# On VectorE, the front stages of each u unit before the unit's four dot products

## The edit

VectorE alone goes through a list of its own, made from `PROGRAM`. For every u unit the front stages that stand behind it, up to the next u or v unit, are put in front of its dots, and a `coef` (the product of gelu and gates of the tile before) in front of those. The dots come in two halves of two, one directly behind the other. TensorE, ScalarE, GpSimd and the DMA queues keep their orders, and every instruction keeps its operands and its waits.

```diff
+def for_vector():
+    out, moved = [], set()
+    for p, item in enumerate(PROGRAM):
+        if item[0] == "u":
+            e = p + 1
+            while e < len(PROGRAM) and PROGRAM[e][0] not in ("u", "v"):
+                e += 1
+            early = [x for x in PROGRAM[p + 1:e] if x[0] == "front"]
+            early = [x for x in PROGRAM[p + 1:e] if x[0] == "coef"] + early
+            out += [x + (0,) for x in early] + [item + (0,), item + (1,)]
+            moved = set(early)
+        elif item in moved:
+            continue
+        else:
+            out.append(item + (0,))
+    return out
...
-            for kind, a, b in PROGRAM:
+            for kind, a, b, part_of in for_vector():
                 if kind == "front":
                     front(a, b)
                 elif kind == "u":
                     if b == 0:
                         dve.wait_ge(hn_loaded, a + 1)
-                    for j in range(QN):
+                    for j in range(2 * part_of, 2 * part_of + 2):
```

## The program it belongs to

```python
def hybrid_mixer(hn, ...):          # attention + retention, then two gates and w_out
    ...
def peer_ffn(hn, w_query, sub_keys_1, sub_keys_2, expert_u, expert_v):
    q = (hf @ w_query).reshape(T, PEER_HEADS, 2, PEER_HALF)
    s1 = jnp.einsum('thc,kc->thk', q[:, :, 0], sub_keys_1)
    s2 = jnp.einsum('thc,kc->thk', q[:, :, 1], sub_keys_2)
    v1, i1 = lax.top_k(s1, 16); v2, i2 = lax.top_k(s2, 16)
    ...                                          # 16 best of the 256 sums
    def block_fn(args):                          # 128 tokens
        xb, ib, gb = args
        u = expert_u[ib]
        a = jnp.einsum('td,thkd->thk', xb, u)    # the dots
        coef = gb * jax.nn.gelu(a, approximate=False)
        vv = expert_v[ib]
        return jnp.einsum('thk,thkd->td', coef, vv)
```

## Where the time went without the edit

| | before |
|---|---|
| median of 3 runs (lowest to highest) | 3596.55 us (3595.25 to 3598.35) |
| the profiled execution: its own time / its span | 3596.75 us / 3594.4 us |
| busy: TensorE / VectorE / ScalarE / GpSimd | 62% / 55% / 10% / 54% |
| moved by DMA | 1279.01 MB, mean 356 GB/s |
| VectorE dots (L1275), 1024 of them | 1225.0 us busy, 1219 ns each |
| VectorE idle ahead of the dots | 818.7 us, of it 789.0 us put down to the gather of a u row |
| GpSimd gathers (L506), u and v, 1024 each | 972.3 and 976.0 us busy |
| DMA's share of the chain that ended last | 30%, of it 23% rows of v and 7% rows of u |

### One profiled run, no edit

One profiled execution on the slowest core, in us unless ns is written; L12 is line 12 of the kernel. 1 busy time (PEld: TensorE's weight loads), 2 busy tenths in 40 slices (PEclk: granted clock), 3 DMA queues, 4 the chain that ended last, 5 costly groups with the idle time before them and its releaser, 6 DMA issues.

```text
span 3594.4 us, 27569 instructions
## 1 busy us (share of the span) xinstructions
PE 2225.6 (62%) x8762; PEld 982.4 (27%) x8762; DVE 1991.6 (55%) x4736; ACT 351.2 (10%) x756; POOL 1954.5 (54%) x2064
## 2 busy tenths in 40 slices
PE   7998777956676687555676687555433333333354
PEld 4545534433232232222332332232100000000011
DVE  2213787665687864454587764454788644444300
ACT  1211122110101210000011210000001000000000
POOL 0001222236556565566656665567777777777775
PEclk9999987987788798767788898876655655555678
DMA  4244765779999999999999999999999999999998
GB/s 164 94 144 170 288 230 200 270 300 407 395 386 397 359 405 405 408 407 409 393 382 405 357 405 405 408 407 410 409 405 404 405 407 405 410 407 409 407 410 347
DMA packets 390047, 1279.01 MB, mean 356 GB/s; under 512 B 35280, under 2 KB 40400, under 8 KB 389904
## 3 DMA queue, kind: packets, MB, share of 16 engines
q0 software_dynamic: 295376, 1075.19, 75.9%
q1 hardware_dynamic: 88912, 181.61, 13.9%
q10 hardware_dynamic: 5616, 20.45, 1.4%
HBM read 1264.53 MB, written 12.58 MB: 355 GB/s over the span
## 4 chain that ended last, share of the span: by engine, by line
PE 31%; DMA 30%; POOL 15%; DVE 14%; issue 8%; ACT 1%; DVEq 0%; POOLq 0%; ACTq 0%; SPq 0%
DMA rows<-in_peer_v,indexT 23%; PE work L520 16%; POOL rows L506 15%; PE vsum L721 9%; DMA rows<-in_peer_u,index_of 7%; DVE rows L1275 5%; PE work L685 3%; PE work L514 1%; DVE arena L950 1%; DVE top_i L948 0%; DVE top_i L954 0%; DVE arena L1088 0%; ACT arena L759 0%; PE work L697 0%; DVE pick_i L948 0%
## 5 line engine op out<-in xcount | busy, mean ns | idle before, releaser
L1275 DVE CUSTOM_DVE_ANT_0 rows<-rows,hn_now 128x1024 f32<-128x1024 f32 x1024 | 1225.0, 1219 | 818.7 <-DMA rows<-in_peer_u,index_of 789.0
L506 POOL DMA_INDIRECT rows<-in_peer_u,index_of x1024 | 972.3, 950 | 1291.4 <-PE vsum L721 409.1
L721 PE MATMUL vsum<-rows,zcoef 128*32 128x512 f32 x4096 | 774.1, 894 | 1035.9 <-DMA rows<-in_peer_v,indexT 1034.4
L506 POOL DMA_INDIRECT rows<-in_peer_v,indexT x1024 | 976.0, 953 | 327.7 <-issue 292.0
L520 PE MATMUL work<-arena 128*128 128x512 f32 (+1 forms) x2176 | 964.4, 600 | 47.4 <-DVEq L1072 18.3
L721 PEld LDWEIGHTS vsum<-rows,zcoef 128*32 128x32 f32 x4096 | 153.9, 141 | 1557.1 <-issue 1552.2
L520 PEld LDWEIGHTS work<-arena 128*128 128x128 f32 x2176 | 419.2, 197 | 580.6 <-issue 549.5
L759 ACT ACTIVATE arena<-work 128x512 f32<-128x512 f32 (+1 forms) x256 | 150.3, 587 | 1469.6 <-PE work L520 515.6
L685 PE MATMUL work<-arena 128*128 128x256 f32 x1024 | 245.8, 401 | 9.7 <-issue 8.9
L685 PEld LDWEIGHTS work<-arena 128*128 128x128 f32 x1024 | 205.3, 204 | 66.9 <-issue 36.4
L514 PE MATMUL work<-const,arena 128*128 128x128 f32 x488 | 89.8, 346 | 204.0 <-DVE arena L1097 64.3
(11 more groups left out here) (137 smaller groups left out, 1207.2 us busy)
## 6 DMA issues: line engine op xcount, KB each, us to landing
arena<-in_w_in SPq DMA_DIRECT2D x44, 2048.0 KB, 13.0
arena<-in_peer_w_query SPq DMA_DIRECT2D x16, 2048.0 KB, 19.7
arena<-in_w_ret_branch SPq DMA_DIRECT2D x8, 2048.0 KB, 15.2
arena<-in_w_out SPq DMA_DIRECT2D x8, 2048.0 KB, 16.0
rows<-in_peer_u,index_of POOLq DMA_INDIRECT x1024, 9.0
rows<-in_peer_v,indexT POOLq DMA_INDIRECT x1024, 9.2
arena<-in_x SPq DMA_DIRECT2D x16, 512.0 KB, 19.7
arena<-in_w_att_branch SPq DMA_DIRECT2D x4, 2048.0 KB, 12.0
```

Of the source, the lines that this page charges most:

```text
L506: pool.indirect_dma_start(rows[:, n % RING], None, table, bass.IndirectOffsetOnAxis(ap=places, axis=0),).then_inc(row_landed[n % RING], 16)
L721: last = pe.matmul(vsum[half][32 * j:32 * j + 32, :], zcoef[:, j, i % 8], rows[:, n % RING, half * CW:(half + 1) * CW], start=(i == 0), st ...
L1275: dve.tensor_tensor_reduce(out=rows[:, n % RING], in0=rows[:, n % RING], in1=hn_now[:], scale=1.0, scalar=0.0, op0=ALU.mult, op1=ALU.add, ...
```

## A guess before measuring

The prediction took the DMA engines to bound the kernel from about 850 us on, and the engines each other in the u-only stretch before; 3596.6 - 6.9 = about 3590 us, range 3562 to 3630.

## On the chip

The edit cost 1.2% of the run time.

The change makes the kernel slower: 3640.18 us (median of 4 runs, 3634.2 to 3646.62) against 3597.45 us, a ratio of 1.0122 (95% interval 1.0109 to 1.0135), or about 43 us. The profiled execution took 3634.2 us, with a span of 3632.1 us. The bytes (1279.01 MB) and the busy times of all engines are those of before within 10 us.

What follows compares the result with a forecast made beforehand.

Steps and rivals of the forecast that it cites:

- From 850 us on the DMA engines bound it: From about 850 us to the end: DMA engines bind; VectorE's order changes nothing if buffers come free; its dots wait 368.9 us.
- A delay of a few us per unit is absorbed: DMA-bound stretch: stages before dots free u buffers later by the stage, a few us per unit, at no cost.
- 6.9 us come back at the first u unit: u-only stretch, after the first head's gates: the next head's top fills VectorE's idle time, 6.9 us saved.
- The strongest way to be slower: Groups 2 and 3: 10 units each lose 2.5 us to TensorE stages holding dots, about 3640 us; slower had chance 0.30.

## Review

### Why the prediction was wrong

**The main cause.** The change made the kernel 43 us slower (3640.18 for 3597.45 us). The 43 us come from front stages that VectorE reached before their TensorE part was ready. The change put each stage ahead of the u unit's dots on VectorE alone, while on TensorE it still stood behind the previous v unit. VectorE's waits for TensorE and ScalarE inside stages rose from 102.7 to 309.0 us at the eight lines that carry them (900 to 2400 us), the rows that had landed meanwhile kept their buffers, and GpSimd's waits for a free buffer rose from 344.8 to 389.9 us. The rate of the DMA engines fell from 390 to 376 GB/s between 900 and 1400 us. With TensorE's front stages put one v unit earlier as well, the kernel took 3596.54 us, a ratio of 1.0002 (0.9992 to 1.0011) to the kernel before, with VectorE's order unchanged.

**"From 850 us on the DMA engines bound it, and moving work on VectorE changes nothing as long as buffers come free in time."** Right in the main, and the condition is what failed. In the stretches with the stages of groups 2 and 3 (900 to 1400 and 1700 to 2200 us) the kernel before moved 390 GB/s, less than the 408 GB/s it moved between them; with the change buffers came free too late there, and it moved 376 and 379 GB/s.

**"A delay of a few us per unit is absorbed."** This is the step that failed, and it put the time at about 3590 us, at most 3630. It judged the delay by the length of the stage, as if the stage were VectorE's work alone. For VectorE's own work it holds: with only top, pick and index in front, which put the end of a dot 16.3 us behind its gather's issue instead of 14.8, the kernel took 3600.63 us, a ratio of 1.0009 (0.9999 to 1.0019). It doesn't hold for stages shared with TensorE, whose price is the wait and not the work: with the whole change that mean was 20.1 us, and GpSimd's longest wait for a dot rose from 3.0 to 14.3 us. With TensorE's stages one v unit earlier as well it was 15.3 us, and the loss was gone. The means are over the u units from 900 to 1560 us. The wait list of the kernel before showed few such waits, 102.7 us at those eight lines, only because VectorE spent the time on the dots first.

**"6.9 us come back at the first u unit."** The step was right about the start and wrong about what follows. VectorE began the second head's top at 344.85 instead of 356.84 us, but two stages later it needs ScalarE's exp, and that stands in ScalarE's order behind twelve copies for the query and key stages of the other heads, which TensorE feeds. The exp came at 390.08 us (391.15 before), so the wait for it grew from 8.58 to 18.79 us and about 1 us was left. With the change made for the first 35 u units alone the kernel took 3601.08 us, a ratio of 1.0012 (1.0002 to 1.0022): no gain, and some 4 us lost, for which no cause is shown. Removing a wait on an engine pays only up to the next wait for an engine that didn't move.

**"The strongest way to be slower: stages that need TensorE, behind the previous v unit, hold the dots long enough to starve the ring; about 3640 us."** This mechanism is what happened. That the time agrees as well (3640.18 us) is luck: the 2.5 us for each of 20 units were a guess, and its sum, 50 us lost less 6.9 us gained, isn't what was measured. The issue times of the gathers put 20 us of the loss into group 2's stretch and 15 us into group 3's, and the 6.9 us were not gained. Being slower was given a chance of 0.3, and this time was left out of the range. The sign of it was in the order of the list: what one engine does earlier must be ready earlier on the others.

The Trainium skill, Perfetto Trace Analysis, section Optimization Strategy, says to look for the gaps on the engine that one optimizes and to make the dependencies that end them start sooner; repeated bubbles there can mean too few buffers. By that rule the traces agree: the gaps were GpSimd's waits for a buffer, and what mattered was when TensorE's part started, not how busy VectorE was. Whether a deeper ring would hide the wait was not tried.

What stays open is how much of a wait inside a stage is lost for good. Of the 309.0 us, 142.2 are waits of the last gate stages and the output projection, and in the u units with these no top, pick or index stands beside them. Yet the gathers fall no further behind there: the change is 24.1 us late at gather 460 and 22.9 at 580, then 37.9 at 972 and 40.0 at 1092. The lasting loss falls in the 32 u units ahead of each of these stretches, most of which have a stage of either kind in front. That suggests that the two add up, VectorE's own work and the wait, but no kernel was run with the shared stages in front alone, so it isn't shown. With only top, pick and index in front the ratio was 1.0009, with the shared stages too 1.0122.

### What to carry to other kernels

When several engines walk one program order and hand banks or results back and forth inside a stage, moving the stage on one of them turns the other's lateness into a wait in front of whatever now stands behind it; move the stage on all of them or on none (here: VectorE alone 1.0122, TensorE alone 1.0583, both 1.0002). Before such a move, split the stages by whether the engine waits inside them: those VectorE did alone moved at next to no cost here (1.0009), and brought nothing. And follow a saved wait to the next semaphore of an engine that stays as it was before counting it as a gain.

### What the runs showed of the hardware

In both kernels the gathers of 4 KB rows settle at nearly the same rate where nothing stalls them, at granted clocks of 0.50 and 0.65 of TensorE's full one. One stretch of each (busy us and count of each engine, then granted clock, DMA share and GB/s), first before, then after:

```profile
3000.00:3100.00 100.00, 33.84 (x149) 6.32 (x145) 47.58 (x81) 2.90 (x4) 72.39 (x78) 0.50 1.02 406
```

```profile
3000.00:3100.00 100.00, 32.55 (x152) 6.58 (x156) 46.13 (x81) 0.00 (x0) 73.08 (x78) 0.65 1.03 409
```

The clock was at its lower level of 1.2 GHz throughout in one and for part of the time at 2.4 GHz in the other, with TensorE busy for a third of the time in both, and both issued 78 gathers in the 100 us. The loss doesn't arise in this stretch, and where it arises the granted clocks are alike (0.85 and 0.84 from 900 to 1400 us, 0.84 in both from 1700 to 2200 us), so the clock isn't its cause.

The Trainium skill, DMA: Bandwidth & Descriptors, section Bandwidth, gives about 358 GB/s for each core where both cores of an HBM domain stream, and 425 GB/s measured for a 16 MB transfer of one core. Here, with one core at work, the two stretches show 406 and 409 GB/s, so the higher figure is the one to compare with.
